# A fused two-block kernel on one core: first stretch reordered, and one feed-forward tile placed ahead of an attention loop

## Chip, cores, metric

One NeuronCore of a Trainium2 chip runs the whole kernel in one launch. The metric is device microseconds (us); before the change it is 1806.98 us, the median of three runs.

## What is computed

Two transformer blocks of batch 1, 256 tokens, width 1024, all in float32. The first mixes differential attention with a state-space (Mamba-2) branch and ends in PEER, a feed-forward layer that gathers 128 experts per token; the second has a recurrent layer, a sparse attention layer and two squared-ReLU feed-forwards. Cut to the parts that the change touches:

```python
# first block
y = (y + d_skip[:, None] * xh).reshape(b, s, 2048) * silu(z)          # state-space branch, gated
y = rms_norm(y.reshape(b, s, 4, 512), norm_w) @ w_ssd                  # four groups of 512, each normed
x = layer_norm(ALPHA * x + gate1 * ((g_attn * y_attn + g_ssd * y) @ w_out))
out = einsum('thk,thkd->td', g * gelu(einsum('thkd,td->thk', expert_u[eidx], h)), expert_v[eidx])
# second block
x = x + sq_relu_mlp(rms(x + rglru(rms(x))))                            # layer 0: up0, down0
q_lat = einsum('bshd,hdc->bshc', q, w_uk) * 64 ** -0.5                 # layer 1: latent queries, 16 heads
p = softmax(q_lat . c_sel + bias);  o = einsum(p, c_sel) -> w_uv -> w_o
x = x + square(relu(rms(x) @ w_up)) @ w_down                           # layer 1: up1, down1
```

## The kernel before

Every engine has its own program, written out by hand in the order in which the engine shall work; semaphores join them. Activations lie transposed, features on the 128 partitions and tokens along the row.

**First stretch.** TensorE (PE) multiplies weight tiles of 256 columns (1 MB, read through a ring of four slots) with all 256 tokens (`project`, L747). Beside the z columns go the eight heads of the differential attention: a head's probabilities are transposed, the next head's scores are made (L818, L819) and the values attended (L834, L835). Small results go through four PSUM banks in the fixed order of `plan_jobs`; a job may begin when the job four places earlier has been taken out of its bank, so the scores of head 5 need the banks of the two cumulative sums (`cum0`, `cum1`, made at L866 to L869, copied out by VectorE (DVE) at L2242). `head_var` (L2156, L2158) takes the sum of squares of the head before. ScalarE (ACT) copies projections out (`copy_out`, L1542; `g_out(t)` for the gate tiles g), runs Silu over 24 convolved chunks (L1605, semaphore `conv_ready`), Silu over Z (L1607) and a square root (L1609), then one `segment` and `decay` a state-space head. PE waits for all 24 chunks before it transposes them (L896).

Then the state-space result YS is squared and summed in four groups, ACT takes the roots (L1656), and DVE's `group_norm(g)` makes a reciprocal (L2306) and four products (L2309) a group over all 256 tokens, with the last attention tile's `attn_out(3)` (L2295) between the second and the third group. PE's `ssd_tile(u, i)` (L947) multiplies YS with eight weight tiles, first for u = 0, tokens 0 to 127, then u = 1. From here the tokens are two streams, **stream one** (u = 0) and **stream two** (u = 1).

**Gathers.** For n from 0 to 255 (128 per stream) GpSimd issues an indirect DMA of 1 MB (L1472) into one of eight, later seven, buffers; DVE's `dot(n)` (L2490), ACT's `gelu(n)` and `weight(n)` (L1703, L1710, L1718) and PE's `weigh_value(n)` (L1073) follow, and the last frees the buffer for a later gather. Stream one's layers of the second block are threaded in by tests on n in each engine's loop: `rms2(0, "mix0")` on DVE at n = 139 (L2550, L2553), the attention's `probs_exp` on ACT at n = 229 and 232 (L1834) and `normalise` on DVE at n = 232 and 235. PE's `latent_queries(0)` stands at n = 218 (L1193).

**Tail.** After the gathers PE runs down a written list of tiles for both streams (`tile2`, L1106: 16 matmuls of 128 columns a tile); `plan_entries` gives the same list to the SP queue, which loads the tiles into seven slots. In stream two's attention, `latent_queries(1)` multiplies 16 heads by 64 rows each: head h lies on the lower or upper 64 partitions by its parity, and `query_heads(q)` gives a bank four heads of one parity. Then three times a tile of stream one's `down1` and `logits(1, i)` (L1206), and eight rounds of `transpose_probs` (L1215), `logits`, `head_values` (L1235), one more `down1` tile and `attend_latents` (L1227). `transpose_probs(1, p)` waits for DVE's `normalise(1, p)` (L2701, L2704), which stands behind `shift_logits(1, p + 2)` (L2686).

Of the kernel before, what the change touches and what calls it, by code (L numbers as in the profile page):

```python
# [74 lines left out]
def plan_entries():  # L75

    out = []

    def add(name, tiles, u):
        out.extend((name, i, u) for i in tiles)  # L80

    add("rec_in", range(8), 0)
    add("rec_out", range(4), 0)
    add("up0", range(16), 0)
    add("down0", range(16), 0)
    add("att_in", range(7), 0)
    add("att_out", range(4), 0)
    add("up1", range(9), 0)
    add("rec_in", range(8), 1)
    add("up1", range(9, 12), 0)  # L90
    add("rec_out", range(4), 1)
    add("up1", range(12, 14), 0)
    add("up0", range(16), 1)
    add("down0", range(16), 1)
    add("up1", range(14, 16), 0)
    add("att_in", range(7), 1)
    add("down1", range(11), 0)
    add("att_out", range(4), 1)
    add("down1", range(11, 14), 0)
    add("up1", range(2), 1)  # L100
    add("down1", range(14, 16), 0)
    add("up1", range(2, 16), 1)
    add("down1", range(16), 1)
    return out
# [146 lines left out]
def program(nc, io):  # L251
# [4 lines left out]
    with ctx:  # L256
# [395 lines left out]
        def _(sp):  # L652
# [36 lines left out]
            for t in range(TILE0["query"], FRONT):  # L689
                s = t % SLOTS  # L690
                if t == TILE0["query"]:
                    sp.wait_ge(S(f"tile_landed{s}"), 16 * (t // SLOTS - 1))
                    sp.wait_ge(S(f"tile_used{s}"), t // SLOTS - 2)
                    sp.dma_start(ring[:, s, :], io["stream"][t + OUT_TILES]).then_inc(S(f"tile_landed{s}"), 16)
                    sp.wait_ge(S("homes_landed"), 128)
                    sp.wait_ge(S("ys_ready"), 4 * GROUPS)
                    sp.dma_start(UV[3], io["stream"][t + OUT_TILES + 1]).then_inc(S("homes_landed"), 16)
                    continue
                else:
                    sp.wait_ge(S(f"tile_used{s}"), t // SLOTS)  # L700
                sp.dma_start(ring[:, s, :], io["stream"][t + OUT_TILES]).then_inc(S(f"tile_landed{s}"), 16)
# [20 lines left out]
        def _(pe):  # L722
# [206 lines left out]
            def ssd_tile(u, i):  # L929
# [13 lines left out]
                for c in range(2):  # L943
                    for k in range(DC):
                        if u == 0 and t == 0 and c == 0:
                            pe.wait_ge(S("ys_ready"), DC * g + k + 1)
                        mm = pe.matmul(o[:, c * P:(c + 1) * P], w[:, k, c * P:(c + 1) * P], YS[:, DC * g + k, us(u)],  # L947
                                       start=(g == 0 and k == 0 and c == 0), stop=(g == 1 and k == DC - 1), skip_group_check=True)
# [236 lines left out]
            def latent_queries(u):  # L1185
# [3 lines left out]
                for q in range(4):  # L1189
                    o = open_bank(pe, ("ql", u, q))  # L1190
                    for e, h in enumerate(query_heads(q)):
                        a, b = 64 * (h % 2), 64 * (h % 2) + 64
                        mm = pe.matmul(o[:, e * P:(e + 1) * P], UK[a:b, h // 2, :], QT2[u][a:b, h // 2, :],  # L1193
                                       start=True, stop=True)
                    made(mm, ("ql", u, q))
# [178 lines left out]
            for i in range(3):  # L1374
                tile2(0, "down1", i, ready=hidden(0, 1))
                logits(1, i)
            for p in range(8):
# [5 lines left out]
                tile2(0, "down1", 3 + p, ready=None if p else hidden(0, 1))  # L1383
# [4 lines left out]
            tile2(0, "down1", 11)  # L1388
            square_sum(1, "mlp1")
            tile2(0, "down1", 12)  # L1390
            tile2(0, "down1", 13)
            for i in range(16):
                tile2(1, "up1", i, ready=None if i else normed(1, 3))
                if i == 1:
                    tile2(0, "down1", 14)
# [110 lines left out]
        def _(act):  # L1506
# [94 lines left out]
            g_out(0)  # L1601

# [3 lines left out]
            g_out(1)  # L1606
            act.activation(Z[:, :, :], Z[:, :, :], ACT.Silu).then_inc(S("z_ready"), 1)  # L1607
            act.wait_ge(S("da_var"), HEADS)
            act.activation(MIX[:, :, :], MIX[:, :, :], ACT.Sqrt).then_inc(S("da_rstd"), 1)  # L1609

# [243 lines left out]
            for n in range(SLOTS_ALL):  # L1854
# [84 lines left out]
                if n in (229, 232):  # L1939
# [99 lines left out]
        def _(dve):  # L2039
# [137 lines left out]
            for h in range(HEADS):  # L2177
# [23 lines left out]
                if h == 2:  # L2201
# [23 lines left out]
                    did(dve.tensor_tensor(H_SHIFT, H_SHIFT, mod[:, 24:32], ALU.add))  # L2225
                if h:
                    head_var(h - 1)
# [11 lines left out]
                if h == 4:  # L2239
                    for t in range(TT):  # L2240
                        wait_made(dve, f"cum{t}")
                        taken(dve.tensor_copy(cum[:, t, :], bank(f"cum{t}")[:, 0:32]), f"cum{t}")  # L2242
                        wait_taken(dve, f"cum{t}")
# [60 lines left out]
            def group_norm(g):  # L2304
                wait_taken(dve, ("gn", g))
                did(dve.reciprocal(AUX[:, 28 + g, :], AUX[:, 28 + g, :]))  # L2306
                settle()
                for k in range(4 * g, 4 * g + 4):
                    dve.scalar_tensor_tensor(YS[:, k, :], YS[:, k, :], pc("ssd_norm_w", k), AUX[:, 28 + g, :], ALU.mult, ALU.mult)\  # L2309
                        .then_inc(S("ys_ready"), 1)  # L2310
# [10 lines left out]
            group_norm(0)  # L2321
            group_norm(1)
            attn_out(3)
            group_norm(2)
            group_norm(3)
            dve.wait_ge(S("ys_ready"), 4 * GROUPS)
# [386 lines left out]
            for n in range(SLOTS_ALL):  # L2713
# [51 lines left out]
                if n == 139:  # L2765
# [35 lines left out]
                if n in (232, 235):  # L2801
# [162 lines left out]
```

## Time and profile before

| what | value |
|---|---|
| timed runs | 1804.71, 1806.98 (median), 1809.32 us |
| the profiled execution's own time | 1801.48 us |
| span of its instructions | 1799.6 us |
| TensorE busy (matmul, weight load) | 87%, 69% of the span |
| VectorE, ScalarE, GpSimd busy | 50%, 31%, 19% |
| bytes moved by DMA | 564 MB, mean 313 GB/s |
| mean granted TensorE clock | 0.936 of full speed |

All rows below come from that one execution; their times count from the first instruction. A busy TensorE there includes matmuls that run at the lower clock, and a share over the whole span mixes stages with different limits, so each stage is read by itself.

### The profile page before, as it was taken

What the parts mean: (1) busy time and instruction counts of PE and PEld (TensorE: products, weight loads), DVE (VectorE), ACT (ScalarE), POOL (GpSimd) and SP (SyncE); (2) the same over time, 40 slices, a digit from 0 to 9 for tenths busy, and PEclk for the clock granted to TensorE, in tenths of its full rate; (3) what the DMA queues carried; (4) which work ended last, traced back from release to release, by engine and by line L of the source; (5) the groups of instructions that cost most, each with busy time, mean ns of one, the idle gap of its engine ahead of it and who ended that gap; (6) DMA issues with size and microseconds to landing.
All of it is one profiled execution on the core that took longest, in us unless ns stands there. A gap on an engine that the chain in (4) does not pass through costs nothing.

```text
span 1799.6 us, 28114 instructions
## 1 busy us (share of the span) xinstructions
PE 1566.7 (87%) x11196; PEld 1250.2 (69%) x11196; DVE 902.5 (50%) x2350; ACT 564.6 (31%) x1558; POOL 335.5 (19%) x319
## 2 busy tenths in 40 slices
PE   4999999999989777656786989786899999999998
PEld 4888878889965332111554877562579999989998
DVE  5653474652667666666878655667353210321200
ACT  0112225840244344434483221336424100132000
POOL 0000000000143334444333221335300000020000
PEclk9999999999999787878898999897999999999999
DMA  9873348381499999999999999999977988746884
GB/s 397 348 277 104 137 121 254 119 333 44 164 420 394 421 421 422 421 419 421 385 407 415 420 421 420 421 417 373 415 282 253 324 292 296 258 166 221 288 290 137
DMA packets 85587, 564.08 MB, mean 313 GB/s; under 512 B 8864, under 2 KB 17600, under 8 KB 18000
## 3 DMA queue, kind: packets, MB, share of 16 engines
q0 software_dynamic: 39776, 289.46, 39.3%
q1 hardware_dynamic: 38000, 248.70, 37.6%
q10 hardware_dynamic: 7680, 24.11, 4.1%
q8 instruction: 89, 1.46, 0.3%
q14 instruction: 42, 0.34, 0.1%
HBM read 558.01 MB, written 4.23 MB: 312 GB/s over the span
## 4 chain that ended last, share of the span: by engine, by line
PE 67%; DMA 16%; DVE 8%; ACT 5%; issue 2%; POOL 1%; ACTq 0%; SPq 0%; DVEq 0%
PE PS L1106 31%; PE PS L747 13%; DMA ring<-in_stream_dram 6%; PE PS L1073 6%; DMA AUX<-in_peer_uv_dram,SCR 6%; DMA CONV<-in_peer_uv_dram,SCR 4%; PE PS L1053 2%; PE PS L947 2%; PE PS L969 2%; PE PS L811 2%; PE PS L786 1%; DVE AUX L2490 1%; PE PS L1006 1%; ACT PROJ L1718 1%; PE PS L1148 1%
## 5 line engine op out<-in xcount | busy, mean ns | idle before, releaser
L1106 PEld LDWEIGHTS PS<-H,ring 128*128 128x128 f32 x2176 | 251.9, 195 | 28.9 <-issue 28.0
L1106 PE MATMUL PS<-H,ring 128*128 128x128 f32 x2176 | 258.5, 280 | 6.5 <-DMA ring<-in_stream_dram 5.4
L1073 PE MATMUL PS<-AUX,PROJ 64*64 64x512 f32 x920 | 153.8, 750 | 121.3 <-ACT PROJ L1718 121.0
L1106 PEld LDWEIGHTS PS<-PROJ,ring 128*128 128x128 f32 x1760 | 203.0, 195 | 24.7 <-issue 13.7
L1106 PE MATMUL PS<-PROJ,ring 128*128 128x128 f32 x1760 | 208.7, 279 | 7.4 <-DMA ring<-in_stream_dram 6.9
L747 PE MATMUL PS<-H,ring 128*128 128x256 f32 x896 | 197.5, 381 | 0.0
L1472 POOL DMA_INDIRECT AUX<-in_peer_uv_dram,SCR x122 | 136.9, 1122 | 296.9 <-PE PS L1073 265.2
L747 PEld LDWEIGHTS PS<-H,ring 128*128 128x128 f32 x896 | 169.7, 191 | 24.6 <-issue 2.1
L2490 DVE CUSTOM_DVE_ANT_0 AUX<-AUX,PROJ 128x1024 f32<-128x1024 f32 x122 | 147.9, 1220 | 64.7 <-DMA AUX<-in_peer_uv_dram,SCR 64.6
L1073 PEld LDWEIGHTS PS<-AUX,PROJ 64*64 64x64 f32 x920 | 29.0, 153 | 205.0 <-ACT PROJ L1718 193.0
L2490 DVE CUSTOM_DVE_ANT_0 CONV<-CONV,PROJ 128x1024 f32<-128x1024 f32 x100 | 123.0, 1236 | 59.8 <-DMA CONV<-in_peer_uv_dram,SCR 59.8
L1472 POOL DMA_INDIRECT CONV<-in_peer_uv_dram,SCR x100 | 112.7, 1127 | 190.9 <-PE PS L1073 133.8
L1703 ACT ACTIVATE small<-small 128x1 f32<-128x1 f32 x256 | 51.0, 199 | 304.0 <-DVE small L2490 299.4
L1073 PE MATMUL PS<-CONV,PROJ 64*64 64x512 f32 x712 | 108.1, 691 | 33.4 <-ACT PROJ L1718 33.1
L2615 DVE TENSOR_TENSOR X<-PS,X 128x256 f32<-128x256 f32 x32 | 13.6, 424 | 214.3 <-PE PS L1106 214.3
L1106 PE MATMUL PS<-H,AUX 128*128 128x128 f32 x832 | 94.9, 275 | 0.0
L1106 PEld LDWEIGHTS PS<-H,AUX 128*128 128x128 f32 x832 | 93.9, 192 | 0.0
L1106 PE MATMUL PS<-PROJ,AUX 128*128 128x128 f32 x800 | 92.3, 276 | 1.5 <-DVE PROJ L2610 1.5
L1106 PEld LDWEIGHTS PS<-PROJ,AUX 128*128 128x128 f32 x800 | 90.7, 192 | 2.4 <-issue 2.1
L1718 ACT ACTIVATE PROJ<-con,small 128x64 f32<-128x64 f32 x232 | 80.7, 348 | 22.1 <-ACT small L1710 1.1
L1073 PEld LDWEIGHTS PS<-CONV,PROJ 64*64 64x64 f32 x712 | 22.7, 147 | 91.3 <-ACT PROJ L1718 76.7
L1481 POOL TENSOR_TENSOR PROJ<-PROJ 128x256 f32<-128x256 f32 x12 | 8.9, 739 | 405.4 <-ACT PROJ L1751 405.3
(407 smaller groups left out, 2140.8 us busy)
## 6 DMA issues: line engine op xcount, KB each, us to landing
ring<-in_stream_dram SPq DMA_DIRECT2D x172, 1024.0 KB, 6.6
AUX<-in_stream_dram SPq DMA_DIRECT2D x52, 1024.0 KB, 4.9
AUX<-in_ada_dram POOLq DMA_DIRECT2D x16, 1024.0 KB, 9.9
PROJ<-in_ada_dram ACTq DMA_DIRECT2D x4, 1024.0 KB, 19.9
AUX<-in_ada_dram SPq DMA_DIRECT2D x4, 1024.0 KB, 20.2
AUX<-in_stream_dram ACTq DMA_DIRECT2D x4, 1024.0 KB, 13.4
PROJ<-in_stream_dram ACTq DMA_DIRECT2D x3, 1024.0 KB, 38.2
bias_skewed<-AUX ACTq DMA_DIRECT2D x1, 3072.0 KB, 37.3
```

The source lines that it names most:

```text
L747: mm = pe.matmul(acc(n, c), w[:, k, c * P:(c + 1) * P], src[:, g * DC + k, :], start=(g == 0 and k == 0 and (c == 0 or groups == 1)), stop ...
L786: mm = pe.matmul(PS[:, t, c * TOK:(c + 1) * TOK], w[:, k, c * P:(c + 1) * P], H[:, k, :], start=(k == 0 and c == 0), stop=(k == DC - 1), s ...
L811: mm = pe.matmul(acc(n, c), H[:, k, c * P:(c + 1) * P], w[:, k, :], start=(k == 0), stop=(k == DC - 1))
L947: mm = pe.matmul(o[:, c * P:(c + 1) * P], w[:, k, c * P:(c + 1) * P], YS[:, DC * g + k, us(u)], start=(g == 0 and k == 0 and c == 0), stop ...
L969: mm = pe.matmul(o[:, c * P:(c + 1) * P], w[:, k, c * P:(c + 1) * P], MIX[:, k, us(u)], start=(k == 0), stop=(k == DC - 1))
L1053: mm = pe.matmul(acc(n, c), w[:, k, c * P:(c + 1) * P], H[:, k, :], start=(k == 0), stop=(k == DC - 1))
L1073: mm = pe.matmul(y_half(t, r)[64 * c:64 * c + 64, :], DIAG[turn % ND][rows, :], UV[b][rows, D + 512 * c:D + 512 * (c + 1)], start=(k == 0) ...
L1106: mm = pe.matmul(acc2(u, n)[:, c * P:(c + 1) * P], w[:, k, c * P:(c + 1) * P], src, start=(g == 0 and k == 0 and (c == 0 or groups == 1)), ...
L1472: pool.indirect_dma_start(out=UV[b], out_offset=None, in_=io["peer_uv"], in_offset=bass.IndirectOffsetOnAxis(ap=EIDX[:, n // SPT, n % SPT: ...
L1703: act.activation(GEL[:, n % 16:n % 16 + 1], DOT[:, n % 16:n % 16 + 1], ACT.Gelu).then_inc(S("gelu_ready"), 1)
L1718: act.activation(DIAG[turn % ND], IDENT64, ACT.Copy, scale=W16[:, col:col + 1]).then_inc(S("diag_ready"), 1)
L2490: dve.tensor_tensor_reduce(UV[b][:, 0:D], UV[b][:, 0:D], H2T[n // SPT], 1.0, 0.0, ALU.mult, ALU.add, DOT[:, n % 16:n % 16 + 1]).then_inc(S ...
```

## The change

Six edits. (a) DVE copies the cumulative sums out of their banks before `head_var(3)`, not after it. (b) ACT runs the 24 Silu chunks before it copies gate tile 0 out, and Silu over Z and the root before gate tile 1. (c) `group_norm` takes one stream at a time: all four groups for stream one, then `attn_out(3)`, then all four for stream two; `ys_ready` counts to 32 in place of 16, and the SP queue's load into the buffer that holds the roots waits for 32. (d) In the gather loop `rms2(0, "mix0")` moves from n = 139 to 140, the first `probs_exp` pair from 229 to 228, the first `normalise` pair from 232 to 231. (e) `latent_queries` opens two banks and alternates heads of the two parities. (f) A fourth `down1` tile stands ahead of stream two's rounds, each later one moves up by one, and `plan_entries` follows.

```diff
-    add("down1", range(11), 0)
+    add("down1", range(12), 0)
     add("att_out", range(4), 1)
-    add("down1", range(11, 14), 0)
+    add("down1", range(12, 15), 0)
     add("up1", range(2), 1)
-    add("down1", range(14, 16), 0)
+    add("down1", range(15, 16), 0)
...
-                    sp.wait_ge(S("ys_ready"), 4 * GROUPS)
+                    sp.wait_ge(S("ys_ready"), 8 * GROUPS)
...
-                        if u == 0 and t == 0 and c == 0:
-                            pe.wait_ge(S("ys_ready"), DC * g + k + 1)
+                        if t == 0 and c == 0:
+                            pe.wait_ge(S("ys_ready"), 4 * GROUPS * u + DC * g + k + 1)
...
-                for q in range(4):
-                    o = open_bank(pe, ("ql", u, q))
-                    for e, h in enumerate(query_heads(q)):
...
+                for q in (0, 2):
+                    banks = [open_bank(pe, ("ql", u, q + r)) for r in range(2)]
+                    for e in range(4):
+                        for r in range(2):
+                            h = query_heads(q + r)[e]
...
+            tile2(0, "down1", 3, ready=hidden(0, 1))
             for p in range(8):
                 transpose_probs(1, p)
...
-                tile2(0, "down1", 3 + p, ready=None if p else hidden(0, 1))
+                tile2(0, "down1", 4 + p)
...
-            tile2(0, "down1", 11)
+            tile2(0, "down1", 12)
             square_sum(1, "mlp1")
-            tile2(0, "down1", 12)
             tile2(0, "down1", 13)
+            tile2(0, "down1", 14)
             for i in range(16):
                 tile2(1, "up1", i, ready=None if i else normed(1, 3))
                 if i == 1:
-                    tile2(0, "down1", 14)
                     tile2(0, "down1", 15)
...
-            g_out(0)
             for c in range(24):
                 act.wait_ge(S("conv_sum"), c + 1)
                 act.activation(CONV[:, c, :], CONV[:, c, :], ACT.Silu).then_inc(S("conv_ready"), 1)
-            g_out(1)
+            g_out(0)
             act.activation(Z[:, :, :], Z[:, :, :], ACT.Silu).then_inc(S("z_ready"), 1)
             act.wait_ge(S("da_var"), HEADS)
             act.activation(MIX[:, :, :], MIX[:, :, :], ACT.Sqrt).then_inc(S("da_rstd"), 1)
+            g_out(1)
...
-                if n in (229, 232):
+                if n in (228, 232):
                     probs_exp(0, 2 * (n == 232))
...
+                if h == 4:
+                    for t in range(TT):
+                        wait_made(dve, f"cum{t}")
+                        taken(dve.tensor_copy(cum[:, t, :], bank(f"cum{t}")[:, 0:32]), f"cum{t}")
+                        wait_taken(dve, f"cum{t}")
                 if h:
                     head_var(h - 1)
...
-            def group_norm(g):
+            def group_norm(g, u):
                 wait_taken(dve, ("gn", g))
-                did(dve.reciprocal(AUX[:, 28 + g, :], AUX[:, 28 + g, :]))
+                did(dve.reciprocal(AUX[:, 28 + g, us(u)], AUX[:, 28 + g, us(u)]))
...
-            group_norm(0)
-            group_norm(1)
+            for g in range(GROUPS):
+                group_norm(g, 0)
             attn_out(3)
-            group_norm(2)
-            group_norm(3)
-            dve.wait_ge(S("ys_ready"), 4 * GROUPS)
+            for g in range(GROUPS):
+                group_norm(g, 1)
+            dve.wait_ge(S("ys_ready"), 8 * GROUPS)
...
-                if n == 139:
+                if n == 140:
                     rms2(0, "mix0", "mix_g", 0)
...
-                if n in (232, 235):
+                if n in (231, 235):
                     normalise(0, 2 * (n == 235))
```

ACT at the end of the attention heads, before (L1605 and L1607 are Silu over the convolution and over Z, L1609 the root, L1542 gate tiles 0 and 1):

```order
L1585 ACTIVATE PROJ<-PROJ 128x256
L1542 ACTIVATE PROJ<-PS 128x256 x2
L1605 ACT_TABLE_LOAD
L1605 ACTIVATE CONV<-CONV 128x256 x24
L1542 ACTIVATE PROJ<-PS 128x256 x2
L1607 ACTIVATE PROJ<-PROJ 128x4096
L1609 ACT_TABLE_LOAD
L1609 ACTIVATE PROJ<-PROJ 128x2048
```

The same place after the change, where line numbers are 1 to 3 higher:

```order
L1588 ACTIVATE PROJ<-PROJ 128x256
L1606 ACT_TABLE_LOAD
L1606 ACTIVATE CONV<-CONV 128x256 x24
L1545 ACTIVATE PROJ<-PS 128x256 x2
L1608 ACTIVATE PROJ<-PROJ 128x4096
L1610 ACT_TABLE_LOAD
L1610 ACTIVATE PROJ<-PROJ 128x2048
L1545 ACTIVATE PROJ<-PS 128x256 x2
```

Both gate copies moved behind Silu work, and the number of table loads is the same.

DVE at the group norms, before (L2295 is `attn_out`, L2332 the first product after them):

```order
L2295 TENSOR_TENSOR PROJ<-PS,PROJ 128x256 x2
L2306 RECIPROCAL AUX<-AUX 128x256
L2309 SCALAR_TENSOR_TENSOR PROJ<-PROJ,par,AUX 128x256 x4
L2306 RECIPROCAL AUX<-AUX 128x256
L2309 SCALAR_TENSOR_TENSOR PROJ<-PROJ,par,AUX 128x256 x4
L2295 TENSOR_TENSOR PROJ<-PS,PROJ 128x256 x2
```

The same place after the change:

```order
L2297 TENSOR_TENSOR PROJ<-PS,PROJ 128x256 x2
L2308 RECIPROCAL AUX<-AUX 128x128
L2311 SCALAR_TENSOR_TENSOR PROJ<-PROJ,par,AUX 128x128 x4
L2308 RECIPROCAL AUX<-AUX 128x128
L2311 SCALAR_TENSOR_TENSOR PROJ<-PROJ,par,AUX 128x128 x4
L2308 RECIPROCAL AUX<-AUX 128x128
L2311 SCALAR_TENSOR_TENSOR PROJ<-PROJ,par,AUX 128x128 x4
L2308 RECIPROCAL AUX<-AUX 128x128
L2311 SCALAR_TENSOR_TENSOR PROJ<-PROJ,par,AUX 128x128 x4
L2297 TENSOR_TENSOR PROJ<-PS,PROJ 128x256 x2
```

Ahead of `attn_out(3)` stand four half-width groups in place of two of full width; four more half-width ones follow it.

PE where stream two's rounds begin, before (L1193 is `latent_queries`, the others as named above):

```order
L1193 MATMUL PS<-PROJ,AUX 128x128 x16
L1106 MATMUL PS<-PROJ,AUX 128x128 x16
L1206 MATMUL PS<-V,PROJ 128x256 x2
L1106 MATMUL PS<-PROJ,AUX 128x128 x16
L1206 MATMUL PS<-V,PROJ 128x256 x2
L1106 MATMUL PS<-PROJ,AUX 128x128 x16
L1206 MATMUL PS<-V,PROJ 128x256 x2
L1215 MATMUL PS<-con,PROJ 128x128 x4
```

The same place after the change:

```order
L1195 MATMUL PS<-PROJ,AUX 128x128 x16
L1106 MATMUL PS<-PROJ,AUX 128x128 x16
L1209 MATMUL PS<-V,PROJ 128x256 x2
L1106 MATMUL PS<-PROJ,AUX 128x128 x16
L1209 MATMUL PS<-V,PROJ 128x256 x2
L1106 MATMUL PS<-PROJ,AUX 128x128 x16
L1209 MATMUL PS<-V,PROJ 128x256 x2
L1106 MATMUL PS<-PROJ,ring 128x128 x16
L1218 MATMUL PS<-con,PROJ 128x128 x4
```

One tile of 16 matmuls now stands between the third `logits` and the first transposes.

## Rows read from the trace of the kernel before

**Rows 1.** The page, busy tenths of 40 slices of 45 us.
```profile
PE   4999999999989777656786989786899999999998
...
DMA  9873348381499999999999999999977988746884
```

**Rows 2.** Timeline: start, us, engine, line, operation, [idle before <- releaser]; attention head 4.
```profile
235.46 0.42 DVE L2156 TENSOR_SCALAR PROJ<-PS 128x256 f32<-128x256 f32 x1 [2.78 <-PE PS L840]
...
237.77 0.60 PE L818 MATMUL PS<-PROJ 64*128 64x128 f32 x3 [2.02 <-DVE dts L2242]
```

**Rows 3.** Windows: stretch, length, engines' busy us, then granted clock, DMA share, GB/s.
```profile
237.70:241.00 3.30, 3.23 (x13) 2.40 (x14) 2.02 (x12) 0.10 (x1) 0.51 (x1) 0.61 0.23 94
241.00:244.00 3.00, 3.00 (x13) 2.56 (x12) 2.96 (x9) 2.45 (x10) 0.00 (x0) 0.86 0.00 0
...
308.20:312.00 3.80, 3.74 (x32) 3.44 (x32) 3.05 (x6) 3.80 (x4) 0.00 (x0) 1.00 0.57 237
```

**Rows 4.** Timeline, ACT and PE at the convolution's Silu.
```profile
292.29 0.42 ACT L1585 ACTIVATE PROJ<-PROJ 128x256 f32<-128x256 f32 x1
...
300.75 7.45 ACT L1605 ACTIVATE CONV<-CONV 128x256 f32<-128x256 f32 x24
...
308.26 3.89 PE L896 MATMUL PS<-con,CONV 128*128 128x128 f32 x32 [2.17 <-ACT CONV L1605]
```

**Rows 5.** Chain that ended last, in order of time: the cumulative rows' load.
```profile
292.66 13.59 DMA SCR<-cum_rows
```

**Rows 6.** Timeline, DVE and PE at the group norms and the first `ssd_tile` pass.
```profile
392.75 1.75 DVE L2306 RECIPROCAL AUX<-AUX 128x256 f32<-128x256 f32 x1 [1.52 <-ACT AUX L1656]
...
398.91 3.73 PE L947 MATMUL PS<-PROJ,V 128*128 128x128 f32 x32
...
405.86 8.04 PE L947 MATMUL PS<-PROJ 128*128 128x128 f32 x56 [1.70 <-DVE PROJ L2309]
...
420.88 10.88 PE L947 MATMUL PS<-PROJ,ring 128*128 128x128 f32 x96
...
431.60 10.88 PE L969 MATMUL PS<-PROJ,AUX 128*128 128x128 f32 x96
```

**Rows 7.** Timeline, DVE's `rms2(0, "mix0")` and the dot behind it.
```profile
873.72 0.95 DVE L2550 RECIPROCAL SCR<-SCR 128x128 f32<-128x128 f32 x1 [4.96 <-ACT SCR L1756]
...
874.71 2.19 DVE L2553 SCALAR_TENSOR_TENSOR H<-X,par,SCR 128x128 f32<-128x128 f32 x8
...
876.81 1.22 DVE L2490 CUSTOM_DVE_ANT_0 AUX<-AUX,PROJ 128x1024 f32<-128x1024 f32 x1
```

**Rows 8.** Timeline, PE: `weigh_value(140)`, just ahead of `rec_in`.
```profile
879.16 1.09 PE L1073 MATMUL PS<-AUX,PROJ 64*64 64x512 f32 x8 [1.99 <-ACT PROJ L1718]
```

**Rows 9.** Windows of 10 us in the gathers.
```profile
860.00:870.00 10.00, 5.03 (x31) 1.54 (x30) 7.75 (x16) 5.60 (x13) 3.14 (x3) 0.82 1.01 421
...
880.00:890.00 10.00, 10.00 (x74) 8.89 (x71) 9.58 (x34) 2.21 (x8) 1.88 (x2) 0.83 0.93 334
...
1250.00:1260.00 10.00, 10.00 (x62) 4.90 (x55) 3.31 (x7) 5.06 (x16) 3.96 (x4) 0.72 0.82 300
```

**Rows 10.** Timeline, ACT around its first pair of `probs_exp`.
```profile
1231.57 0.35 ACT L1718 ACTIVATE PROJ<-con,small 128x64 f32<-128x64 f32 x1
...
1234.12 1.28 ACT L1834 ACT_TABLE_LOAD   x1
...
1238.62 1.28 ACT L1703 ACT_TABLE_LOAD   x1
```

**Rows 11.** Timeline, PE in stream two's attention.
```profile
1574.58 2.79 PE L1193 MATMUL PS<-PROJ,AUX 64*128 64x128 f32 x32 [0.68 <-ACT PROJ L1760]
...
1592.83 0.63 PE L1215 MATMUL PS<-con,PROJ 128*128 128x128 f32 x4 [1.96 <-DVE PROJ L2704]
```

**Rows 12.** Windows behind that wait.
```profile
1592.80:1596.00 3.20, 3.17 (x14) 2.91 (x15) 0.93 (x6) 0.81 (x3) 0.00 (x0) 0.61 0.41 174
1596.00:1599.60 3.60, 3.60 (x30) 3.60 (x29) 0.77 (x3) 0.00 (x0) 0.00 (x0) 0.87 0.00 0
```

More of the change, by code:

```diff
@@ L1188, in latent_queries @@
                 wait_col_taken(pe, u, "att_in", 6)
-                for q in range(4):
-                    o = open_bank(pe, ("ql", u, q))
-                    for e, h in enumerate(query_heads(q)):
[L1192 to L1195, printed above, removed]
+                for q in (0, 2):
[3 more added lines that the diff above has]
+                            h = query_heads(q + r)[e]
+                            a, b = 64 * (h % 2), 64 * (h % 2) + 64
+                            mm = pe.matmul(banks[r][:, e * P:(e + 1) * P], UK[a:b, h // 2, :], QT2[u][a:b, h // 2, :],
+                                           start=True, stop=True)
+                            if e == 3:
+                                made(mm, ("ql", u, q + r))
             def logits(u, b):
@@ L2238, in _ @@
                         .then_inc(S("dta_ready"), 1)
[L2239 to L2243, printed above, removed]
             head_var(HEADS - 1)
@@ L2302, in add_squares @@
                 dve.tensor_tensor(a[:, 0, :], a[:, 0, :], a[:, 1, :], ALU.add).then_inc(S("squares_added"), 1)
-            def group_norm(g):
+            def group_norm(g, u):
                 wait_taken(dve, ("gn", g))
-                did(dve.reciprocal(AUX[:, 28 + g, :], AUX[:, 28 + g, :]))
+                did(dve.reciprocal(AUX[:, 28 + g, us(u)], AUX[:, 28 + g, us(u)]))
                 settle()
                 for k in range(4 * g, 4 * g + 4):
-                    dve.scalar_tensor_tensor(YS[:, k, :], YS[:, k, :], pc("ssd_norm_w", k), AUX[:, 28 + g, :], ALU.mult, ALU.mult)\
-                        .then_inc(S("ys_ready"), 1)
+                    dve.scalar_tensor_tensor(YS[:, k, us(u)], YS[:, k, us(u)], pc("ssd_norm_w", k), AUX[:, 28 + g, us(u)],
+                                             ALU.mult, ALU.mult).then_inc(S("ys_ready"), 1)
             did(dve.tensor_tensor(IDENT64, ident[:, 0:64], ident[:, 64:P], ALU.add))
```

## Prediction

> **What bounds the kernel.** I read the 40 slices first [rows 1]. DMA stands at nine tenths from slice 12 to slice 28, about 495 to 1300 us. There the kernel is bound by bytes: 421 GB/s at a share of 1.01 [rows 9]. What TensorE loses there costs nothing, unless it lets the DMA queues run dry. Before and after that stretch TensorE is busy in nearly every slice, and its waits are time lost. So the chain of waits and the timeline were read for TensorE's idle times before 495 and after 1320, and windows of 10 us for slices in which DMA fell below 421 GB/s. Behind some idle times I looked at the granted clock, of 2.4 GHz when it reads 1.00 and of 1.2 at half.
>
> **(a) Sums copied first.** PE stood 2.02 us before head 5's scores, released by DVE's copies of the cumulative sums [rows 2]. Those sums were made before the sum of squares for which DVE sat idle 2.78 us, so the copies fit into that idle time and `head_var`, 2.1 us long, moves behind them. The wait goes: 2.0. Behind it the clock read 0.61 over 3.3 us and 0.86 over 3.0 [rows 3]: lost 0.39 x 3.3 + 0.14 x 3.0 = 1.7 us. I take that as gained too, since TensorE had stood idle just before: **3.7**, bounds 2.0 and 3.7. The other bound has a reason: behind the 2.17 us idle of (b) the clock read 1.00 [rows 3], so an idle time doesn't always cost clock. Late next would be `head_var(3)`, whose bank is wanted by `attend(4)`: taken after 0.42 us, it is early.
>
> **(b) Silu before the gate copy.** ACT was free at 292.7, waited for gate tile 0, and did Silu from 300.75 to 308.2; PE waited 2.17 us for the last chunk [rows 4]. Now Silu begins some 6 us sooner and ends near 302, before PE is through gate tile 1 at 306.1. Gain **2.2**. Gate tile 0 is copied 3 us later than before, with PE at the transposes until 315, and Z and the root are early as well. Late next is the load of the cumulative rows, landed at 306.25 [rows 5]; ACT now wants it near 309. As (a) moves its issue too, it isn't in the way.
>
> **(c) Group norms by stream.** PE's first pass has 128 matmuls, from 398.91 to 431.60: 32.7 us [rows 6]. Its last 48 took 431.60 - 420.88 = 10.72, so 0.223 each, and 128 without a wait take 28.6. Lost: 4.1, of which 1.70 is the wait at 405.86 and the rest clock and pacing by DVE. At half width a reciprocal and its successor are 0.99 us apart and eight products take 2.19 [rows 7]: one group takes 0.99 + 1.10 = 2.1. Four end at 392.75 + 8.4 = 401.1; PE wants groups 2 and 3 at 402.5. The wait goes: **4.1**, bounds 1.7 and 4.1. DVE then does `attn_out(3)` and stream two's groups until 410.3, 3 us later than now; the product queued behind them frees the bank that PE wants at 413.2, and the queue behind SP's later load has nothing due before 450. The Trainium skill (VectorE: DVE Perf Modes, section on the TRN2 errata) says that operations reading SBUF pay a fixed extra latency each, so that rows of 512 elements or more are to be preferred, and this speaks against halves of 128. The rows agree that a half costs more than half: 0.95 against 1.75 for the reciprocal [rows 6, 7]. But the sum goes by when the first eight products of stream one are wanted, and the 3 us that halving adds fall on stream two.
>
> (a) to (c) make **10.0** before the first gather. The gathers' issue hangs on this chain, so the DMA-bound stretch begins and ends 10.0 earlier.
>
> **(d) The gather loop.** `rms2(0, "mix0")` waited 4.96 us for ACT at the head of DVE's queue, and the dot behind it ran at 876.81 without a wait for data [rows 7]: it could have run in that gap. `weigh_value(140)` waited 1.99 us [rows 8], and `rec_in` stands behind it. DMA then had a dip, 334 GB/s over 10 us against 421, 2.1 us of bytes [rows 9]. PE's lead can fill that: **2.0**, bounds 0 (if the dip only moves) and 2.0. The first pair of `probs_exp` took ACT from 1234.12 to 1238.62, table loads beside it, and ACT was free for it from 1231.92 [rows 10]. It now starts 2.2 earlier, and one more dot's gelu and weight come ahead of the second pair, so from n = 233 on things run some 1.4 earlier (an estimate: 2.2 less about 0.8). In return n = 229 waits 4.5 us longer and its buffer's next gather goes out that much later. DMA ran at 300 GB/s from 1250 to 1260, 2.9 us lost [rows 9]. I take **1.4**, with the bounds 3 lost (the later gather leaves the queues dry) and 3 won; it is nearest to ACT's rows, since ACT's two blocks are what held the buffers.
>
> **(e) Latent queries.** 16 matmuls took 2.79 us, as 13 at 0.215: neighbours in the same half of the rows go one after the other, and only at the three changes of parity do two overlap [rows 11]. Alternating, eight pairs take 8 x 0.215 = 1.7. Gain for stream two **1.0**, bounds 0 and 1.1. Stream one's, at n = 218, is hidden by DMA: nothing.
>
> **(f) The fourth tile.** PE waited 1.96 us for DVE's `normalise` [rows 11], then the clock read 0.61 over 3.2 us and 0.87 over 3.6 [rows 12]: 1.2 + 0.5 = 1.7. A tile of 3.6 us now stands in that gap, and DVE is done 1.9 us after the third logits. The tile's work is not new: **3.6**, bounds 1.9 and 3.6. Each round keeps its tile, and every weight tile keeps its place in the load order. Between `up1` 1 and 2 one tile stands where two stood; PE had no wait there, and ACT's copy is what it would wait for.
>
> **Sum.** 3.7 + 2.2 + 4.1 + 2.0 + 1.4 + 1.0 + 3.6 = **18.0 us**. The profiled execution took 1801.48 us, 5.5 below the median of the timed runs; it becomes 1783.5. Against the median, 1806.98 - 18.0 = **1789**.
>
> **Rivals.**
> 1. *The gathers swallow the front's gain.* If the gather stretch ended at a fixed time, 10.0 of 18.0 would go: 1799. For it: the chain that ended last runs through PE, DVE and ACT as well as through DMA in there. Against it: every transfer in there is issued by work that moves along, and DMA has no slack to soak up a lead. Chance 0.12.
> 2. *Moved Exp starves DMA.* ACT blocked at n = 228 holds back a gather when few are in flight, and (d) loses 3 where I have 3.4 won: 18.0 - 6.4 = 11.6 won, 1795. For it: seven buffers, each held by ACT's block. Against: three more gathers were on their way. Chance 0.13.
> 3. *Halves cost as much as wholes.* Stream one's products would come at 407 as now, losing (c)'s 4.1, and stream two's 14 us later, at 421. PE at its fifth tile, 413.2 + 4.1 = 417.3, would wait for the product behind them until 422, with clock 6.4. Left: 18.0 - 4.1 - 6.4 = 7.5, 1799. The Trainium skill's errata section points that way; rows 7 show halves at 0.99 and 0.27. Chance 0.05.
> 4. *Slower: stream two's rounds lose step.* If each round's transposes came to wait for DVE as the first did, 1.9 and 1.7 of clock, seven rounds would lose 25; with (f) gone that is 14.4 - 25 = 11 slower, 1818. It decides from more than four such rounds (14.4 / 3.6). Against it: each round still holds one tile, and DVE's three operations of a round take under 2 us of some 6. Chance 0.03.
>
> **Numbers.** The forecast has 0.64, the rivals 0.33, no change of any kind 0.03. Ends: all upper bounds (3.7, 2.2, 4.1, 2.0, 3.0, 1.1, 3.6) give 19.7 won, 1787, and some 5 less if the timed runs come out like the profiled one: 1782. All lower ones (2.0, 2.2, 1.7, 0, -3, 0, 1.9) give 4.8, 1802; rivals 1 and 3 end at 1799, and I close there. Range 1782 to 1799. 0.3% is 5.4 us, about what a measurement of this kernel tells from no change. Faster by more 0.91: the forecast and rivals 1 to 3, less 0.03 for the lower ends; within 0.06; slower 0.03.
>
> **What would show it.** Head 5's scores directly behind head 4's transposes; transposes of the convolution directly behind gate tile 1; 128 matmuls of the first pass in some 28.6 us; the first gather some 10 us earlier, and the last one 12 to 14; latent queries of stream two in 1.7 to 1.8 us; no wait and a clock of 1.00 at the first transposes. It is wrong if the first gather is early and the last isn't, if DMA is below 300 GB/s somewhere between 1225 and 1260, or if a wait of over 1 us stands in a round of stream two.

## Result and profile after

The changed kernel takes 1781.07 us, the median of four runs (1778.48 to 1783.42), against 1808.06 for the kernel before, measured beside it: a ratio of 0.9853, 95% interval 0.9833 to 0.9874. That is faster, as forecast, but 0.9 us below the low end of the range. Over the whole study the kernel before ran 102 times with a mean of 1803.0 us (standard deviation 3.9) and the changed one 15 times with a mean of 1780.8 (3.8). The difference is **22.2 us, standard error 1.05**; the prediction had 18.0.

The profiled execution took 1783.42 us (span 1781.5), 18.1 less than that of before. That this equals the sum of the prediction is chance, as the section on why will show: the two executions differ by 3.9 us, 3.3 of it clock, ahead of anything that the change touches.

Busy tenths after, the rows that answer to [rows 1]:

```profile
PE   4999999999989777655787988796889999999998
...
DMA  9963358381498999999999999999987988766884
```

The shape is the same: TensorE bounds both ends and DMA the middle. What changed is to be read from the places themselves.

Timeline after, PE and DVE at head 5, answering to [rows 2]; PE and ACT at the convolution, answering to [rows 4]:

```profile
238.38 0.19 DVE L2231 COPY dts<-PS 128x32 f32<-128x32 f32 x1 [1.81 <-PE PS L866]
238.63 0.68 PE L840 MATMUL PS<-PROJ,con 128*128 128x256 f32 x2
...
239.41 0.42 DVE L2158 TENSOR_SCALAR PROJ<-PS 128x256 f32<-128x256 f32 x1 [0.33 <-PE PS L840]
239.56 0.50 PE L818 MATMUL PS<-PROJ 64*128 64x128 f32 x4
...
293.97 7.46 ACT L1606 ACTIVATE CONV<-CONV 128x256 f32<-128x256 f32 x24
301.33 0.63 ACT L1545 ACTIVATE PROJ<-PS 128x256 f32<-128x256 f32 x2
...
305.87 3.83 PE L896 MATMUL PS<-con,CONV 128*128 128x128 f32 x32
```

Neither of PE's rows has a bracket of idle time any more. The copies (L2231) stand ahead of `head_var` (L2158), and Silu is through at 301.4, 4.4 us before PE wants it.

The group norms after, DVE's first reciprocal and PE's first pass, answering to [rows 6]; then `rms2` in the gather loop, answering to [rows 7], and stream two's attention, answering to [rows 11]:

```profile
390.31 0.95 DVE L2308 RECIPROCAL AUX<-AUX 128x128 f32<-128x128 f32 x1 [1.52 <-ACT AUX L1658]
...
396.46 3.73 PE L947 MATMUL PS<-PROJ,V 128*128 128x128 f32 x32
400.03 7.31 PE L947 MATMUL PS<-PROJ 128*128 128x128 f32 x64
407.18 7.31 PE L947 MATMUL PS<-PROJ,CONV 128*128 128x128 f32 x64
414.33 10.88 PE L947 MATMUL PS<-PROJ,ring 128*128 128x128 f32 x96
425.05 3.18 PE L969 MATMUL PS<-PROJ,AUX 128*128 128x128 f32 x27
...
872.19 0.95 DVE L2552 RECIPROCAL SCR<-SCR 128x128 f32<-128x128 f32 x1 [2.81 <-ACT SCR L1758]
...
1561.01 2.06 PE L1195 MATMUL PS<-PROJ,AUX 64*128 64x128 f32 x32 [0.63 <-issue]
...
1576.41 3.73 PE L1106 MATMUL PS<-PROJ,ring 128*128 128x128 f32 x32
1579.98 0.60 PE L1218 MATMUL PS<-con,PROJ 128*128 128x128 f32 x4
```

The first pass goes from 396.46 to 425.05 without a wait: 28.6 us, as predicted. DVE waits 2.81 at `rms2` where it waited 4.96. The latent queries take 2.06 in place of 2.79, and the transposes follow the fourth tile at once.

Windows after: stretch, length, engines' busy us, clock, DMA share, GB/s. The first is a place that experiment 6 comes back to; the second answers to [rows 3], the next six to [rows 9] and the last to [rows 12]:

```profile
143.30:150.10 6.80, 6.80 (x23) 5.72 (x23) 2.21 (x10) 0.47 (x2) 0.00 (x0) 0.52 0.01 2
238.50:241.80 3.30, 3.30 (x23) 2.60 (x23) 2.62 (x7) 1.27 (x5) 0.00 (x0) 1.00 0.68 236
...
870.00:880.00 10.00, 8.22 (x68) 5.69 (x68) 7.60 (x29) 4.25 (x12) 3.42 (x4) 0.97 0.92 357
880.00:890.00 10.00, 10.00 (x87) 8.02 (x90) 9.65 (x29) 3.14 (x12) 1.98 (x2) 1.00 0.98 383
...
1220.00:1230.00 10.00, 2.28 (x20) 0.42 (x16) 9.89 (x38) 7.13 (x24) 9.05 (x6) 0.78 1.00 382
1230.00:1240.00 10.00, 5.83 (x32) 1.62 (x32) 6.22 (x13) 9.19 (x32) 5.61 (x5) 0.71 0.98 390
1240.00:1250.00 10.00, 8.35 (x68) 4.58 (x72) 6.47 (x13) 6.40 (x22) 4.26 (x4) 1.00 1.02 428
1250.00:1260.00 10.00, 8.37 (x82) 4.21 (x80) 3.51 (x9) 5.19 (x16) 4.97 (x6) 1.00 1.01 419
...
1580.00:1583.00 3.00, 3.00 (x26) 2.90 (x25) 1.45 (x7) 0.60 (x1) 0.00 (x0) 1.00 0.65 169
```

Three windows of the kernel before that belong to these, next to those of [rows 9]:

```profile
870.00:880.00 10.00, 6.24 (x40) 3.62 (x38) 6.21 (x19) 4.64 (x12) 3.12 (x3) 0.84 1.01 401
...
890.00:900.00 10.00, 10.00 (x88) 8.02 (x90) 9.72 (x29) 3.83 (x12) 2.78 (x2) 1.00 0.95 365
...
1240.00:1250.00 10.00, 5.27 (x28) 1.58 (x32) 6.67 (x13) 9.11 (x32) 3.13 (x3) 0.67 0.93 352
```

The clock reads 1.00 behind head 5 and behind the first transposes. From 1240 to 1260 DMA moves 428 and 419 GB/s where it was 352 and 300. A dip remains, earlier and shallower: 382 and 390 from 1220 to 1240. Near 880 a dip remains too, of 357 and 383 where it was 401, 334 and 365.

### The profile page after: what moved, and what is told of

Same layout as the page of the kernel before. It is cut to its first block, busy times and chain, and to the rows that moved or that the text cites. A ratio compares the mean times of both kernels' runs of the same rounds, so it can differ in the third digit from the quotient of the medians.

```text
span 1781.5 us, 28137 instructions
## 1 busy us (share of the span) xinstructions
PE 1558.1 (87%) x11196; PEld 1245.3 (70%) x11196; DVE 905.3 (51%) x2370; ACT 563.8 (32%) x1558; POOL 337.2 (19%) x319
## 4 chain that ended last, share of the span: by engine, by line
PE 69%; DMA 16%; DVE 7%; ACT 5%; issue 2%; POOL 1%; ACTq 0%; SPq 0%; DVEq 0%
PE PS L1106 30%; PE PS L747 14%; DMA ring<-in_stream_dram 6%; DMA AUX<-in_peer_uv_dram,SCR 6%; PE PS L1073 6%; DMA CONV<-in_peer_uv_dram,SCR 3%; PE PS L947 2%; PE PS L1053 2%; PE PS L969 2%; PE PS L811 2%; PE PS L786 1%; DVE AUX L2492 1%; PE PS L1006 1%; PE PS L762 1%; ACT PROJ L1720 1%
## 5 line engine op out<-in xcount | busy, mean ns | idle before, releaser
L1106 PE MATMUL PS<-H,ring 128*128 128x128 f32 x2176 | 254.9, 278 | 6.5 <-DMA ring<-in_stream_dram 5.5
L2492 DVE CUSTOM_DVE_ANT_0 AUX<-AUX,PROJ 128x1024 f32<-128x1024 f32 x122 | 148.1, 1221 | 62.4 <-DMA AUX<-in_peer_uv_dram,SCR 62.3
L1073 PE MATMUL PS<-CONV,PROJ 64*64 64x512 f32 x712 | 104.8, 676 | 28.6 <-ACT PROJ L1720 28.4
L1712 ACT ACTIVATE small<-small,SCR 128x1 f32<-128x1 f32 x256 | 75.4, 295 | 24.0
```

Of the source, the lines that this page charges most:

```text
L1073: mm = pe.matmul(y_half(t, r)[64 * c:64 * c + 64, :], DIAG[turn % ND][rows, :], UV[b][rows, D + 512 * c:D + 512 * (c + 1)], start=(k == 0) ...
L1106: mm = pe.matmul(acc2(u, n)[:, c * P:(c + 1) * P], w[:, k, c * P:(c + 1) * P], src, start=(g == 0 and k == 0 and (c == 0 or groups == 1)), ...
L1712: act.activation(W16[:, col:col + 1], GEL[:, col:col + 1], ACT.Copy, scale=gflat[:, t, k:k + 1])\
L2492: dve.tensor_tensor_reduce(UV[b][:, 0:D], UV[b][:, 0:D], H2T[n // SPT], 1.0, 0.0, ALU.mult, ALU.add, DOT[:, n % 16:n % 16 + 1]).then_inc(S ...
```

## Experiments

Each run gives one profile and some 5 to 12 timed executions; ± is a standard error of means. With 3.8 us from one execution to the next, a mean of 6 is known to about 1.5 us, so a step of 1 us can't be told from none by time alone. Theories: S and A, the steps add up and were sized right; U and B, some are worth more than the trace of before showed.

**1. Both kernels again.** No edit.

> The kernel before, unchanged, for a second profile. Theory S (the steps were sized right, and the 8 us beyond them are between one execution and the next): the timed median stays at 1805 to 1809 and the new profiled execution falls anywhere from 1801 to 1809; where it is slower than 1801.5, the difference stands in single stretches at half clock, at other places than in the first profile, and without a wait of their own. Theory U (a step was sized too small, since the waits cost more in most executions than in the profiled one): the new profile shows, behind the three waits of 2 us at heads 5, the convolution and the first transposes of stream two, or in the gather loop, more than the 3.7, 2.2, 3.6 and 3.4 us that the prediction took.

> The changed kernel, unchanged, for a second profile. Theory S: the timed median stays at 1779 to 1784; a profile without the 3.9 us that the first one lost at the 32 narrow matmuls near 144 us comes out near 1779. Theory U: the profile is near 1779 with that same loss in place, and the additional gain stands in the gather loop or behind it, where the first profile has -5.7 us between the first gather and y_out.

> The changed kernel, unchanged, beside the three others of this call. Both theories: 1778 to 1782, 22 to 24 us faster than before.

Before: 1802.2 ± 1.2 (12 runs). Changed: 1779.1 ± 1.8 (5) and 1782.1 ± 1.8 (6). The new profile of before is already 3.6 us later than the first one at the first norm sum (L840, 168.0 against 164.4 us), some 70 us before anything that the change touches. The new profiles of the changed kernel begin like its first (167.5 and 167.9), so the profile that the prediction was read from was the odd one. Windows of that place, before again:

```profile
143.00:149.80 6.80, 6.80 (x22) 5.81 (x22) 2.21 (x10) 0.46 (x2) 0.00 (x0) 0.50 0.01 2
```

6.8 us at half clock cost 3.4. This part fits S. But the timed means stay 22 apart, which S's 18 doesn't give, and the median of before came out at 1803.0, under the 1805 to 1809 that S had.

**2. The front and the fourth tile, each alone.** Kernel before with (a) to (c), or with (f), as in the diff of the change.

> The kernel before with edits (a) to (c) alone. Theory S: 10.0 us faster, 1797 against a before of 1807, first gather at 457 in the profile. Theory U: 14 us or more faster, since the idle times taken out cost more clock in most executions than in the profiled one. Gathers swallow the gain: 2 us faster or none, first gather early and y_out at 1325 as before.

> The kernel before with edit (f) alone. Theory S: 3.6 us faster (1.9 wait and 1.7 clock), 1803 against 1807. Theory U: 6 us or more. No gain: the wait at the first transposes only moves to a later round or to up1, 1807.

Front alone: 12.6 ± 1.4 faster, ratio 0.9933 (0.9911 to 0.9956). Fourth tile alone: 3.2 ± 1.1, ratio 0.9987 (0.9970 to 1.0003). So the tile has its predicted size, and the front comes out above 10.0, if below U's 14. The profile of the front alone is 13.1 us early at the first gather (457.5 against 470.6) and only 8.1 at stream two's y_out (1320.4 against 1328.5), as if the gathers had swallowed 5. Of these, 3.5 stand between the first gather and y_out of stream one (381.7 against 378.2 us), and their reason is in the windows; the other 1.5 are not explained. Front alone, then before again at the same work, behind a wait of 2.90 and of 2.91 us for ACT's weights:

```profile
526.50:533.30 6.80, 5.65 (x21) 2.46 (x22) 6.52 (x23) 3.34 (x13) 2.69 (x3) 0.53 1.01 412
```

```profile
540.00:547.00 7.00, 6.27 (x40) 3.58 (x40) 6.72 (x22) 3.01 (x11) 2.33 (x2) 1.00 1.01 419
```

The same wait is followed by half clock in the one and by none in the other. It isn't the front that decides, as the first and the third profile of the changed kernel differ in the same way, each behind a wait of 2.91 us:

```profile
529.20:536.20 7.00, 5.84 (x22) 2.62 (x22) 6.69 (x24) 3.36 (x13) 2.71 (x3) 0.51 1.01 415
```

```profile
528.80:535.80 7.00, 5.80 (x36) 3.58 (x40) 6.69 (x24) 3.39 (x13) 2.75 (x3) 1.00 1.02 422
```

From the first gather to y_out of stream one it takes 378 to 379 us in the eight profiles without that stretch, and 380 to 383 in the twelve with it; both occur with the front and without.

**3. The moves in the gather loop, alone.** Kernel before with all of (d), its first move, or its other two:

```diff
-                if n == 139:
+                if n == 140:
                     rms2(0, "mix0", "mix_g", 0)
```

```diff
-                if n in (229, 232):
+                if n in (228, 232):
                     probs_exp(0, 2 * (n == 232))
...
-                if n in (232, 235):
+                if n in (231, 235):
                     normalise(0, 2 * (n == 235))
```

> The kernel before with edit (d) alone, all three of its moves. Theory S: 3.4 us faster in the timed mean (2.0 and 1.4). Theory U: 6 to 9 us faster, which would hold what the four steps left over (the change measured some 23 us between means of many executions, front alone some 12, the fourth tile alone some 3). Rival 2 of the prediction: 3 us slower. In the profile, first gather to y_out of stream two: 858 in three profiles without (d); theory S 854 to 855, theory U 849 to 852.

> The kernel before with the first move of (d) alone: rms2 of stream one one dot later. Theory S: 2.0 us faster, from the first gather to y_out 856, the dip near 880 to 890 us filled to about 400 GB/s. If the dip only moves: no difference. Theory U: over 3 us.

> The kernel before with the other two moves of (d) alone: the first pair of Exp and the first normalise pair one dot earlier. Theory S: 1.4 us faster. Theory U: 4 us or more faster, DMA above 380 GB/s in every 10 us of 1225 to 1265. Rival 2: 3 us slower, DMA under 300 GB/s there.

Faster by 4.5 ± 1.6 (ratio 0.9979, 0.9962 to 0.9997), 2.1 ± 1.4 (0.9985, 0.9968 to 1.0003) and 0.1 ± 1.3 (0.9998, 0.9978 to 1.0017). Alone they fit S. Their profiles went against the means: from the first gather to y_out all of (d) took 859.2 us, near 858 as without it, since a half-clock stretch of the kind above fell into it.

**4. The moves undone, and groups joined.** The changed kernel without all of (d), without its first move, without its other two, without (a) to (c); and the kernel before with (a) to (d).

> The changed kernel with edit (d) undone: (a), (b), (c), (e) and (f) remain. Theory S: 3.4 us slower than the changed kernel, 14.6 us faster than before. Theory U with the rest in (d): 6 to 9 us slower than the changed kernel, 15 us faster than before. Theory that a lead from the front pays only together with (d): only 10 us faster than before, and from the first gather to y_out 862 as in the profile of the front alone.

> The changed kernel with rms2 of stream one back at n = 139. Theory A (each step adds its own gain): 2 us slower than the changed kernel, 21 us faster than before. Theory B (the moves of (d) are worth more behind the early front, some 10 us together against 4.5 alone): 4 to 6 us slower than the changed kernel, 18 us faster than before; from y_out of stream one to the rec_in tiles behind rms2 77.6 us as in the two profiles with the front and without (d), against 73.8.

> The changed kernel with the first Exp pair back at n = 229 and the first normalise pair at 232. Theory A: 0 to 2 us slower than the changed kernel, 22 us faster than before. Theory B: 4 to 6 us slower, 18 us faster than before; DMA loses 4.5 to 5 us again between 1180 and 1270, against 1.6 and 2.1 in the two profiles of the changed kernel.

> The kernel before with edits (a) to (d), without (e) and (f). Theory A: 12.6 and 4.5 give 17 us faster than before. Theory B: 20 us or more faster, as the changed kernel less the 4.4 of (e) and (f).

> The changed kernel with (a) to (c) undone: (d), (e) and (f) remain. Theory A: 4.5, 0.8 and 3.2 give 8.5 us faster than before. Theory B: the same 8.5, and the front's share of the whole is then 15 to 16 and not 12.6. If (d) gains as much here as behind the early front: 13 us faster.

| kernel | runs | mean us | against before, measured beside it |
|---|---|---|---|
| without (d) | 6 | 1790.2 | -12.9 ± 1.1 |
| without `rms2`'s move | 6 | 1784.7 | -17.8 ± 1.7 |
| without the Exp and normalise moves | 6 | 1786.5 | -16.0 ± 1.8 |
| (a) to (d) | 6 | 1784.1 | -18.4 ± 1.9 |
| without (a) to (c) | 6 | 1792.2 | -10.3 ± 1.8 |

Against 1780.8 for the whole, (d) undone costs 9.4 ± 1.3, while alone it gained 4.5 ± 1.6: that speaks for B, as do the 3.9 and 5.7 that its first move and its other two cost undone. The other runs decide less: (a) to (d) at 18.4 lie between A's 17 and B's 20, and without the front the 10.3 agree with the 8.5 that both theories had. A fit of one term for each group to all 232 executions, with terms of their own for the kernels of experiments 5 and 6, gives front 12.3 ± 0.8, `rms2`'s move 3.2 ± 0.7, the Exp and normalise moves 2.5 ± 0.7, tail 3.5 ± 0.8: together 21.5. With a term more for the last two moves behind the early front, this term is 3.4 ± 1.3, the moves alone 1.4 ± 0.8 and the front alone 10.7 ± 1.0. So the gain of these moves may grow with the front. By time that is not beyond doubt, and stage lengths don't show it: from stream one's L1148 matmuls to y_out of stream two it takes 397.0, 400.0 and 403.1 us in the three profiles with these moves and without the front, and 396.3 to 403.7 in the seven with both. DMA without (d), at the place of [rows 9]:

```profile
1230.00:1240.00 10.00, 4.69 (x24) 1.18 (x28) 7.53 (x16) 9.31 (x29) 5.13 (x5) 0.50 0.97 376
1240.00:1250.00 10.00, 5.96 (x36) 2.49 (x32) 6.26 (x13) 7.14 (x26) 3.90 (x4) 0.67 0.98 383
1250.00:1260.00 10.00, 10.00 (x88) 4.80 (x84) 4.53 (x10) 7.26 (x24) 4.76 (x5) 0.94 0.89 335
```

The dip is back (335 at its lowest), and PE stands at half clock ahead of it. One profile doesn't settle that, though: the third of the changed kernel, with the moves, has 339 GB/s from 1230 to 1240.

**5. Exp or normalise.** The changed kernel with one of the two moves:

```diff
-                if n in (231, 235):
+                if n in (232, 235):
                     normalise(0, 2 * (n == 235))
```

```diff
-                if n in (228, 232):
+                if n in (229, 232):
                     probs_exp(0, 2 * (n == 232))
```

> The changed kernel with the first normalise pair back at n = 232; the first Exp pair stays at 228. Theory E (ACT's Exp block is what held the buffers, as the prediction had it): within 1 us of the changed kernel. Theory N (DVE's normalise ahead of a dot is what matters, since the transposes of PE and the buffers behind them hang on it): 3 to 5 us slower than the changed kernel.

> The changed kernel with the first Exp pair back at n = 229; the first normalise pair stays at 231. Theory E: 3 to 5 us slower than the changed kernel, and DVE waits at normalise for ACT's Exp. Theory N: within 1 us.

Exp alone: 1779.9 ± 1.5, ratio 0.9879 (0.9858 to 0.9900), no different from both. Normalise alone: 1783.9 ± 0.2, ratio 0.9896 (0.9877 to 0.9914), 3.1 slower than both. Its six executions lie unusually close together; with the usual 3.8 us from one to the next this difference is known to 1.8. Its profile has DVE wait 0.73 and 0.63 us at the first normalise pair for ACT's Exp, as theory E had it, and the changed kernel's has no such wait. So the runs speak for theory E without settling it. The lengths of single profiles don't show it: from the L1148 matmuls of stream one to y_out of stream two they take 396.6 and 399.1 us, and 396.5 to 403.7 in three profiles of the changed kernel.

**6. The narrow matmuls.** The half clock near 143 us begins during or right behind 32 matmuls of 32 columns (L852). The changed kernel with these in two groups, a projection of 32 matmuls between them; the second time also with normalise back at 232.

```diff
-                    o = open_bank(pe, "dt")
+                    dt_bank = open_bank(pe, "dt")
...
-                    for t in range(TT):
-                        for k in range(DC):
-                            mm = pe.matmul(o[:, 32 * t:32 * t + 32], H[:, k, t * P:(t + 1) * P], wdt[:, k, :],
-                                           start=(k == 0), stop=(k == DC - 1))
-                    made(mm, "dt")
...
+                    if h == 1 and j < TT:
+                        for k in range(DC):
+                            mm = pe.matmul(dt_bank[:, 32 * j:32 * j + 32], H[:, k, j * P:(j + 1) * P], wdt[:, k, :],
+                                           start=(k == 0), stop=(k == DC - 1))
+                        if j == TT - 1:
+                            made(mm, "dt")
                     project(name, t, H)
```

> The changed kernel with the 32 matmuls of 32 columns beside head 1 in two groups of 16, one projection of x, B or C between them. Theory C (these matmuls are what brings the half clock near 143 us): no stretch at half clock between 140 and 155 us, norm of head 1 at 164 to 165 us in the profile, and 3 us faster than the changed kernel in the mean. Theory P (that half clock comes from something else there): 167 to 168 us, and no difference.

> The changed kernel with the 32 narrow matmuls of head 1 in two groups, as in dt_split. Theory C: again no stretch at half clock between 140 and 155 us, norm of head 1 at 164 to 165 us; over both calls a mean of 1778 or less, against 1780.8 of 15 executions of the changed kernel. Theory P: the half clock in about three profiles of four, 167 to 168 us, mean as the changed kernel.

> dt_split, and the first normalise pair back at n = 232 (the Exp pair stays at 228). Theory C: no half clock between 140 and 155 us, mean of 1775 to 1778. Theory P: 1780 as the changed kernel.

Timeline of the changed kernel, without idle time ahead of either row, then of the split one:

```profile
140.69 4.24 PE L852 MATMUL PS<-PROJ,H 128*128 128x32 f32 x32
144.73 23.76 PE L747 MATMUL PS<-H,ring 128*128 128x256 f32 x96
```

```profile
140.01 1.87 PE L859 MATMUL PS<-PROJ,H 128*128 128x32 f32 x16
141.72 7.15 PE L747 MATMUL PS<-H,ring 128*128 128x256 f32 x32
148.71 1.87 PE L859 MATMUL PS<-PROJ,H 128*128 128x32 f32 x16
150.41 14.06 PE L747 MATMUL PS<-H,ring 128*128 128x256 f32 x64
```

The same window of the split one, where the changed kernel had a clock of 0.52 and 23 matmuls:

```profile
143.30:150.10 6.80, 6.80 (x40) 6.14 (x38) 0.00 (x0) 0.66 (x2) 0.00 (x0) 1.00 0.05 8
```

All three profiles of the split reach the first norm sum at 163.7 to 164.5 us; of the 17 others, 13 reach it at 167.0 to 168.3 and four at 164.2 to 164.9. If the split changed nothing, three such in a row would come once in some 80 times (4/17 cubed), so theory C very probably holds for the place. What the half clock costs there is less than 3 us: from the first narrow matmul to the first norm sum it takes 24.3 us in the split profiles and in the four without it, 26.0 in nine and 27.6 in four, so 1.7 in the mean of the 17. For the whole, theory C's 1778 wasn't met: 1780.9 ± 1.3 and 1779.1 ± 1.2, then 1779.4 ± 1.2 with normalise back, together 1779.8 ± 0.7 against 1780.8 ± 1.0. The difference of 1.0 ± 1.2 agrees with 1.7 and with nothing, so no version here beats the changed kernel clearly.

## Why the prediction was right or wrong

Lengths of stages over all 20 profiles, from the starts of the named instructions in their timelines, are less blurred than whole times, since each holds one edit or a few:

| stage | edit | without (profiles) | with (profiles) | gain | predicted |
|---|---|---|---|---|---|
| norm sum (L840) of the second to the fifth head | (a) | 62.3 (7) | 58.0 (13) | 4.3 | 3.7 |
| that to the transposes of the convolution (L896) | (b) | 51.6 (7) | 49.3 (13) | 2.3 | 2.2 |
| first `ssd_tile` pass (L947 to L969) | (c) | 32.9 (7) | 28.6 (13) | 4.3 | 4.1 |
| second norm sum to the first gather | (a) to (c) | 272.8 (7) | 260.8 (13) | 12.0 | 10.0 |
| first gather to y_out of stream one (L1086) | none | 379.6 (7) | 380.5 (13) | -0.9 | 0 |
| that to stream one's L1148 | (d), `rms2` | 76.9 (7) | 73.2 (13) | 3.7 | 2.0 |
| L1148 to y_out of stream two | (d), both moves | 403.9 (7) | 399.0 (10) | 4.9 | 1.4 |
| latent queries of stream two to the end | (e), (f) | 224.8 (7) | 220.5 (12) | 4.3 | 4.6 |

In the front and in stream two's attention the mechanism was as forecast: TensorE's waits of 1.7 to 2.2 us in [rows 2, 4, 6, 11] are gone, no new one of over 1 us took their place, and every round of stream two kept its step. The last gather starts 12.2 us earlier (1298.4 and 1286.2), and DMA stays above 300 GB/s from 1225 to 1260. The steps that failed are **the upper bounds of (a) and (d), and the time that the sum was taken from**. All upper bounds together were 19.7 us, and 22.2 ± 1.05 were measured.

- **(a), its upper bound.** The 3.7 took the clock from one execution, half clock for some 3.4 us behind head 5's wait. Five of seven profiles without (a) show that (61.8 to 62.0 for the stage); two lost 1.3 us more (63.3). So 3.7 is no upper bound. In the profile with (d) alone the clock read 0.53 for twice as long:

```profile
239.60:246.40 6.80, 5.94 (x19) 4.58 (x20) 4.91 (x19) 2.43 (x10) 0.51 (x1) 0.53 0.23 98
```

- **(b) and (c).** 2.3 and 4.3. DVE had four groups of stream one done at 398.5, and PE wanted the last two with its second tile, from 400.0. Halving cost DVE some 2.8 us in all (busy 902.5 before, 905.3 after, with 20 instructions more). The Trainium skill (VectorE: DVE Perf Modes, section on the TRN2 errata) has a fixed extra cost paid by each operation that reads SBUF; the trace agrees, with 0.14 us for each added one. Nothing waited for it, so rival 3 fell: stream one's products came at 391 to 398, not at 407.
- **Between (c) and the first gather**, 0.8 more: a half-clock stretch stood there in six of seven profiles without (c), in five of thirteen with it. The sum of the rows before had no term for it.
- **Rival 1, gathers swallow the front.** They gave back 0.9 ± 0.9 us in the mean of the profiles. Timed, the front's term is 12.3 ± 0.8, or 10.7 ± 1.0 where a joint term takes what (d) gains behind it. Either way it isn't lost.
- **(d), `rms2`.** The prediction priced one window of 10 us (2.1 us of bytes) and took that as its upper bound. The step that failed is this bound. DMA ran below 421 GB/s before and behind that window too: 401, 334 and 365 lack 3.9 us of bytes. The stage shrank by 3.7 ± 0.4, and 3.2 ± 0.7 timed. Nor was the dip closed: at 421 GB/s the rate over the whole stage (394 to 401 GB/s without the move, 407 to 418 with it) lacked 4.2 us of bytes in the mean without it and still 1.8 with it. So bytes account for 2.4 of the 3.7, and where the rest comes from stays open.
- **(d), Exp and normalise.** 1.4 was forecast between -3 and 3. DMA held 390 GB/s and more from 1230 to 1260 in the first profile after, and 339 or more in all three, so rival 2's loss didn't come. The gain is 4.9 ± 0.9 in the stages and 2.5 ± 0.7 in the fit; between the two its size stays open, and the third profile of the changed kernel has none of it. That ACT's Exp block held the buffers back, as the prediction argued, is what experiment 5 speaks for and doesn't settle.
- **(e) and (f).** 4.3 in the stage (timed 3.5 ± 0.8) for 4.6: the queries gained 0.73, not 1.0, as eight pairs took 2.06 and not 1.7; the tile gained 3.6. Rival 4 fell with the first round.
- **The starting point.** The sum was taken from 1806.98, the median of three runs, which lies 4.0 above the mean of 102. From 1803.0 the same 18.0 would have given 1785. The remaining 4.2 us are, by the fit without the joint term, the front (12.3 for 10.0) and (d) (5.7 for 3.4), less 1.1 of the tail; 0.7 is within the error. How they divide between the front and the moves behind it stays open. The profile was 1.5 below that mean, so of the two bases that the prediction had, both were off, on opposite sides.
- **The range.** Its low end let each step gain no more than one profile had shown. All the misses but (e) were gains beyond such a bound or, between (c) and the first gather, one that no term stood for; for (d)'s Exp and normalise that holds in the stages alone.

That the two first profiles differ by 18.1 is a sum of misses: 6.8 us up to the first gather (467.00 and 460.20), where the changed kernel's execution was 3.9 behind by the first norm sum; 6.7 more up to y_out of stream two (1325.7 and 1312.2), where 3.4 were forecast; 4.6 behind it.

## What to carry over

Price a wait of TensorE in a stretch that it bounds as the wait and what the clock may lose behind it, and take the clock's loss as something that varies between executions: an upper bound from a single trace is none. When a stretch is bound by bytes, sum the bytes that a hole in the transfers lacks until the rate is back, since its worst window alone is no upper bound for what filling it gains. To tell single steps of 1 to 4 us, compare lengths of short stages in many profiles rather than whole times, and take the base of a forecast from as many executions as there are.

## What the runs showed of the hardware

- The granted clock fell to half not only behind waits. In 13 of 17 profiles it did so during or right behind 32 matmuls of 32 columns, which TensorE ran in 3.7 to 4.6 us without any idle time, and in none of three once they were in two groups with 7 us of wide matmuls between.
- The same wait in the same program may cost clock or not: in two profiles of the changed kernel a wait of 2.91 us ahead of `weigh_value` was followed by 6.8 us at half clock (windows of 7 us there read 0.51 and 0.53), in the third by none (1.00). The Trainium skill (TensorE: Matmul & The Clock Gate, Part 1) says that the number of matmuls that a kernel runs at the lower clock, counted at its start, varies from run to run. These profiles agree in kind, though in mid-kernel; across executions of one program the time had a standard deviation of 3.8 to 3.9 us.
- Where this kernel is bound by bytes a gain made earlier is kept nearly whole: of 12.0 us ahead of the first gather 0.9 ± 0.9 were given back in the next 380.
